# Stick-breaking attention in a hybrid encoder layer: other steps for the head projections, their low parts behind the softplus, and the second copy of the queries by ScalarE instead of a DMA

## The edit

The projections take other slots: 3 to 6 with two parts each (8 parts in 4 slots), 11 to 16 and 22 to 27 with 2, 1, 1, 1, 1, 2 parts, 33 to 36 with two parts each, and 43 to 46 for slots 3 to 6 of the next head. The high copies start one slot after the last part; the queries' second copy is a third ScalarE copy out of PSUM, in the slot after the first two (in the same slot for the tile of slot 37), and the DMA with its semaphores goes. VectorE's low parts stand behind accumulation and softplus in their slot, one in each of two slots (both in slot 38 for that tile), and wait for all three copies. The splits of the next head's weights are in slots 13 to 20 instead of 12 to 17, 21 and 22. Three logarithms of the norms count on semaphores of their own instead of a shared one (not shown).

```diff
 
 SB_LEAD = 5
 LEAD_BANK = (7, 5)
-SB_PROJECT = ((0, 2, 1), (0, 3, 11), (1, 0, 21), (1, 1, 31), (1, 2, 41))
-SB_AT = {i: [(ahead, n, i - first) for ahead, n, first in SB_PROJECT if first <= i <= first + 8] for i in range(50)}
-SB_PART = {0: (0, 1), 1: (2,), 2: (3,), 3: (4,), 4: (5,), 5: (6,), 6: (7,)}
-SB_HI, SB_LO = 7, 8
-SB_SPLIT = (12, 13, 14, 15, 16, 17, 21, 22)
+EVEN, LONG = (2, 2, 2, 2), (2, 1, 1, 1, 1, 2)
+SB_PROJECT = ((0, 2, 3, EVEN, 7, 2), (0, 3, 11, LONG, 17, 2), (1, 0, 22, LONG, 28, 2), (1, 1, 33, EVEN, 37, 1), (1, 2, 43, EVEN, 47, 2))
+SB_SPLIT = 13
 SB_MULS = [i for i, s in enumerate(SB_STEPS) if s[1] > 0]
...
-            def double_q(h, n):
-                cols = slice(n * TQ, (n + 1) * TQ)
-                sp.wait_ge(sp_act, h * 8 + (2 * n + 1))
-                sp.dma_start(sb_ma[HD:P, cols].bitcast(F32), sb_ma[0:HD, cols].bitcast(F32)).then_inc(sp_dup[n % 2], 16)
-
...
-                        double_q(h + 1, 1)
...
-                    if t < 2:
-                        double_q(h, t + 2)
-                    elif t == 2 and more:
-                        double_q(h + 1, 0)
...
-            for n in range(2):
-                double_q(0, n)
...
                 t, kb, j0 = SB_STEPS[i % N_ST]
                 if kb == 0:
                     n = i // N_ST * NT + t + 1
-                    pe.wait_ge(sp_act, h * 8 + 2 * n)
+                    pe.wait_ge(sp_act, h * 12 + 3 * n)
                     pe.wait_ge(sp_dve, h * 8 + 2 * n)
-                    pe.wait_ge(sp_dup[t % 2], h * 32 + 16 * (i // N_ST * 2 + t // 2 + 1))
                 if i >= 5:
                     pe.wait_ge(sb_w, h * N_ST + (i - 4))
...
             def sb_slot(h, i, more):
-                for ahead, n, at in SB_AT[i]:
-                    if at in SB_PART and (more or not ahead):
-                        if at == 0:
+                for ahead, n, at, parts, _, _ in SB_PROJECT:
+                    if at <= i < at + len(parts) and (more or not ahead):
+                        if i == at:
                             k = ahead * NT + n
-                            pe.wait_ge(sp_act, h * 8 + 2 * k)
+                            pe.wait_ge(sp_act, h * 12 + 3 * k)
                             pe.wait_ge(sp_dve, h * 8 + 2 * k)
-                        project(h + (C_SB + ahead), n, 7, sp_ps, SB_PART[at])
+                        project(h + (C_SB + ahead), n, 7, sp_ps, range(sum(parts[:i - at]), sum(parts[:i - at + 1])))
...
@@ -1103,7 +1087,8 @@
 
                 cols = slice(n % NT * TQ, (n % NT + 1) * TQ)
                 act.wait_ge(sp_ps, h * NT + (n + 1))
-                dst, src, scale = ((sb_ma[0:HD, cols], ps[0:HD, bank, :], HD ** -0.5), (sb_s[HD:P, cols], ps[HD:P, bank, :], 1.0))[k]
+                dst, src, scale = ((sb_ma[0:HD, cols], ps[0:HD, bank, :], HD ** -0.5), (sb_s[HD:P, cols], ps[HD:P, bank, :], 1.0),
+                                   (sb_ma[HD:P, cols], ps[0:HD, bank, :], HD ** -0.5))[k]
                 nc.scalar.activation(dst, src, ACT.Copy, scale=scale).then_inc(sp_act, 1)
...
-                for ahead, n, at in SB_AT[i]:
-                    if at == SB_HI and (more or not ahead):
-                        for k in range(2):
+                for ahead, n, _, _, stack, steps in SB_PROJECT:
+                    if stack <= i < stack + steps and (more or not ahead):
+                        for k in (0, 1, 2) if steps == 1 else (0, 1) if i == stack else (2,):
                             sb_stack_hi(h, ahead * NT + n, k)
-                for dc in range(DC):
-                    if SB_SPLIT[dc] == i:
-                        split_hi(h + (C_SB + 1), NARROW, dc, (sp_ps, h * NT + NT))
+                if SB_SPLIT <= i < SB_SPLIT + DC:
+                    split_hi(h + (C_SB + 1), NARROW, i - SB_SPLIT, (sp_ps, h * NT + NT))
 
             act.wait_ge(trig_out, 32)
             for q in range(2):
                 act.wait_ge(vg_out[q], 1 + 32 * 4 * (N_V + N_G))
             for n in range(2):
-                for k in range(2):
+                for k in range(3):
                     sb_stack_hi(0, n, k, LEAD_BANK[n])
...
             def sb_stack_lo(h, n, k, bank=7):
 
                 cols = slice(n % NT * TQ, (n % NT + 1) * TQ)
-                dve.wait_ge(sp_act, h * 8 + (2 * n + 2))
...
             def sb_slot(h, i, more):
-                for ahead, n, at in SB_AT[i]:
-                    if at == SB_LO and (more or not ahead):
-                        for k in range(2):
-                            sb_stack_lo(h, ahead * NT + n, k)
                 if i >= 5:
                     sb_add(h, i - 5)
                 if 1 <= i and (more or i <= N_ST):
                     sb_softplus(h, i - 1)
-                for dc in range(DC):
-                    if SB_SPLIT[dc] == i - 1:
-                        split_lo(h + (C_SB + 1), NARROW, dc)
+                for ahead, n, _, _, stack, steps in SB_PROJECT:
+                    if stack < i <= stack + steps and (more or not ahead):
+                        for k in (0, 1) if steps == 1 else (i - stack - 1,):
+                            sb_stack_lo(h, ahead * NT + n, k)
+                if SB_SPLIT < i <= SB_SPLIT + DC:
+                    split_lo(h + (C_SB + 1), NARROW, i - SB_SPLIT - 1)
...
```

More of the change, by code:

```diff
@@ L289, in build @@
         x_in = [sem(f"x_in{u}") for u in range(4)]
-        x_sq, x_var, x_y0, x_nr, h_rows, rs_ln = (sem(n) for n in ("x_sq", "x_var", "x_y0", "x_nr", "h_rows", "rs_ln"))
+        x_sq, x_var, x_ln, x_y0, x_nr, h_rows = (sem(n) for n in ("x_sq", "x_var", "x_ln", "x_y0", "x_nr", "h_rows"))
         ht_ps, ht_hi_ok, ht_lo_ok = sem("ht_ps"), sem("ht_hi_ok"), sem("ht_lo_ok")
@@ L296, in build @@
         sp_ps, sp_act, sp_dve = sem("sp_ps"), sem("sp_act"), sem("sp_dve")
-        sp_dup = [sem("sp_dup0"), sem("sp_dup1")]
         sb_z, sb_e, sb_ln, sb_sp, sb_hi, sb_lo, sb_cum, sb_w, sb_o, sb_acc, sb_ch = (
@@ L301, in build @@
         sb_v, sb_yout = [sem("sb_v0"), sem("sb_v1")], [sem("sb_yout0"), sem("sb_yout1")]
-        mm_in, mm_sq, mm_var, mm_ch, mm_y0, mm_h, mm_ps, mm_hi, mm_lo, mm_kv, mm_ka, mm_kd = (
-            sem("mm_" + n) for n in ("in", "sq", "var", "ch", "y0", "h", "ps", "hi", "lo", "kv", "ka", "kd"))
+        mm_in, mm_sq, mm_var, mm_ch, mm_ln, mm_y0, mm_h, mm_ps, mm_hi, mm_lo, mm_kv, mm_ka, mm_kd = (
+            sem("mm_" + n) for n in ("in", "sq", "var", "ch", "ln", "y0", "h", "ps", "hi", "lo", "kv", "ka", "kd"))
         mk_in, mk_hi, mk_lo = sem("mk_in"), sem("mk_hi"), sem("mk_lo")
@@ L325, in build @@
         o_in = [sem(f"o_in{u}") for u in range(4)]
-        o_yg, o_tps, o_thi, o_tlo, o_ps, o_sq, o_ch, o_var, o_y0, o_nr, o_n, o_fin = (
-            sem("o_" + n) for n in ("yg", "tps", "thi", "tlo", "ps", "sq", "ch", "var", "y0", "nr", "n", "fin"))
+        o_yg, o_tps, o_thi, o_tlo, o_ps, o_sq, o_ch, o_var, o_ln, o_y0, o_nr, o_n, o_fin = (
+            sem("o_" + n) for n in ("yg", "tps", "thi", "tlo", "ps", "sq", "ch", "var", "ln", "y0", "nr", "n", "fin"))
         block = ctx.enter_context(nc.Block())
@@ L784, in x_exchange @@
                 pe.matmul(ps[:, X_PAIRED, :], rotperm[:], ring[:, X_SRC, :], start=True, stop=True).then_inc(df_px, 1)
-            pe.wait_ge(sp_act, 8 * SB_H)
+            pe.wait_ge(sp_act, 12 * SB_H)
             pe.wait_ge(sp_dve, 8 * SB_H)
@@ L966, in split_hi, with rsqrt_of @@
                 nc.scalar.activation(w_hi(cols, dc), raw(cols, dc), ACT.Copy).then_inc(w_hi_ok, 1)
-            def rsqrt_of(var, ln, y0, var_ok, n, before, y0_ok):
+            def rsqrt_of(var, ln, y0, var_ok, n, ln_ok, y0_ok):
                 act.wait_ge(var_ok, n)
-                nc.scalar.activation(ln, var, ACT.Ln).then_inc(rs_ln, 1)
-                act.wait_ge(rs_ln, before + n)
+                nc.scalar.activation(ln, var, ACT.Ln).then_inc(ln_ok, 1)
+                act.wait_ge(ln_ok, n)
                 nc.scalar.activation(y0, ln, ACT.Exp, scale=-0.5).then_inc(y0_ok, 1)
@@ L999, in _ @@
                     t = i - 1
-                    rsqrt_of(norm_col(1, t), norm_col(2, t), norm_col(3, t), x_var, t + 1, 0, x_y0)
+                    rsqrt_of(norm_col(1, t), norm_col(2, t), norm_col(3, t), x_var, t + 1, x_ln, x_y0)
                 if 3 <= i < SB + 3:
@@ L1053, in gates @@
                         for q in range(2):
-                            rsqrt_of(col(1, q), col(2, q), col(3, q), mm_var, q + 1, SB, mm_y0)
+                            rsqrt_of(col(1, q), col(2, q), col(3, q), mm_var, q + 1, mm_ln, mm_y0)
                     if b == 7 and cols == NARROW:
@@ L1293, in out_square @@
                                          accum_out=col(g, u)).then_inc(o_sq, 1)
-                rsqrt_of(col(2, u), col(3, u), col(4, u), o_var, i + 1, SB + 2, o_y0)
+                rsqrt_of(col(2, u), col(3, u), col(4, u), o_var, i + 1, o_ln, o_y0)
             for i in range(SB):
@@ L1481, in sb_stack_lo @@
                 cols = slice(n % NT * TQ, (n % NT + 1) * TQ)
-                dve.wait_ge(sp_act, h * 8 + (2 * n + 2))
```

(1 more changed line is left out.)

## The computation

```python
def reference(x, mem, positions, w_in, w_mem_kv, w_out, g_pre, g_post, g_mem, g_subln, df_lambda):
    h = _rmsnorm(x, g_pre[layer])                 # (1, 2048, 1024)
    proj = h @ w_in[layer]
    sb_q, sb_k, sb_v, sb_g, df_q, df_k, df_v, df_g, m_q, m_g = _split_proj(proj)
    y_sb = _stick_breaking(q, k, v) * silu(sb_g)  # 8 heads x 64
    y_df = _diff_attention(...) * silu(df_g)      # 4 heads
    y_m = softmax(mq @ mk.T * scale) @ mv * silu(m_g)
    y = jnp.concatenate([y_sb, y_df, y_m], axis=-1) @ w_out[layer]
    return x + _rmsnorm(y, g_post[layer])

def _stick_breaking(q, k, v):                     # for each block of 128 queries
    z = einsum('bqhd,bkhd->bhqk', qb, k) * scale
    strict = key_idx[None, :] < q_idx[:, None]
    log_1mb = where(strict, log_sigmoid(-z), 0.0)
    between = cumsum(log_1mb, axis=3, reverse=True) - log_1mb
    w = where(strict, exp(log_sigmoid(z) + between), 0.0)
    return einsum('bhqk,bkhd->bqhd', w, v)
```

## The kernel as it stood

| what | value |
|---|---|
| time, median of 3 (lowest to highest) | 1884.81 us (1881.46 to 1886.26) |
| time of the profiled execution | 1886.26 us |
| its span in the trace | 1884.5 us |
| TensorE busy | 1785.1 us, 95% |
| TensorE weight loads | 1525.9 us, 81% |
| VectorE busy | 1254.9 us, 67% |
| ScalarE busy | 1059.4 us, 56% |
| GpSimd busy | 608.1 us, 32% |

### Its profile

The page is one execution under the profiler, slowest core; times in us unless marked ns, Lnnn a source line. Parts: engine busy times, 40 slices in busy tenths (PEclk is TensorE's granted clock), DMA queues, the critical chain, the costliest instruction groups (busy, mean ns, idle before and its releaser), DMA issues.

```text
span 1884.5 us, 34073 instructions
## 1 busy us (share of the span) xinstructions
PE 1785.1 (95%) x11424; PEld 1525.9 (81%) x11424; DVE 1254.9 (67%) x2639; ACT 1059.4 (56%) x2346; POOL 608.1 (32%) x563
## 2 busy tenths in 40 slices
PE   5999999899999999999999999999499999999998
PEld 5999999878888888888888887777377667778886
DVE  6713888768788887778787854344377777754553
ACT  6421112267776676767676643344399999972221
POOL 0000000035454554545555421101057666760000
PEclk9999999999999999999999899999599999999999
DMA  6423223210101010110101013324900414036532
GB/s 220 120 70 112 72 68 112 62 26 13 36 11 33 11 33 11 33 24 21 33 13 36 11 37 122 110 87 114 217 1 29 99 41 84 8 119 230 179 134 79
DMA packets 124464, 135.32 MB, mean 72 GB/s; under 512 B 82512, under 2 KB 95440, under 8 KB 122960
## 3 DMA queue, kind: packets, MB, share of 16 engines
q1 hardware_dynamic: 123744, 130.42, 24.3%
q0 software_dynamic: 624, 3.67, 0.8%
HBM read 87.92 MB, written 41.94 MB: 69 GB/s over the span
## 4 chain that ended last, share of the span: by engine, by line
PE 71%; ACT 10%; DVE 8%; issue 6%; POOL 2%; DMA 2%; SPq 0%; ACTq 0%; DVEq 0%; POOLq 0%
PE ps L715 9%; PE ps L668 6%; PE ps L669 6%; PE ps L670 6%; PE ps L701 5%; PE ps L651 4%; PE ps L653 4%; PE ps L652 4%; PE ps L917 3%; PE ps L919 3%; PE ps L918 3%; ACT p L1201 3%; PE ps L886 3%; PE ps L690 3%; PE ps L689 3%
## 5 line engine op out<-in xcount | busy, mean ns | idle before, releaser
L1699 POOL TENSOR_TENSOR ring_r<-ring,sp_hi 128x512 fp32r<-128x512 f32 (+1 forms) x320 | 360.6, 1127 | 383.6 <-DVE sp_hi L1460 383.6
L715 PEld LDWEIGHTS ps<-v,ring 128*128 128x128 f32 x2176 | 287.0, 193 | 46.6 <-DVE acc L1477 16.1
L715 PE MATMUL ps<-v,ring 128*128 128x65 f32 x2176 | 284.7, 270 | 15.6 <-DVE acc L1477 8.9
L1088 ACT ACTIVATE ring<-ps 128x512 f32<-128x512 f32 (+1 forms) x320 | 171.1, 535 | 193.3 <-PE ps L690 108.5
L651 PE MATMUL ps<-w_hl,ht_hi 128*128 128x256 f32 x768 | 213.6, 278 | 0.7 <-DVE w_hl L1304 0.6
L652 PE MATMUL ps<-w_hl,ht_hi 128*128 128x256 f32 x768 | 213.3, 278 | 0.0
L653 PE MATMUL ps<-w_hl,ht_lo 128*128 128x256 f32 x768 | 213.3, 278 | 0.0
L1579 DVE TENSOR_REDUCE small<-ps 128x1 f32<-128x1024 f32 (+4 forms) x192 | 169.0, 907 | 60.4 <-PE ps L847 49.1
L1457 DVE SCALAR_TENSOR_TENSOR ring<-ring,ps 128x512 f32<-128x512 f32 (+1 forms) x320 | 192.1, 600 | 21.6 <-ACT ring L1093 18.4
L668 PE MATMUL ps<-ht_hi,w_hl 128*128 128x512 f32 x448 | 201.2, 449 | 3.2 <-DVE sb_s L1487 2.3
L1729 POOL TENSOR_TENSOR p<-p 128x1024 f32<-128x1024 f32 (+4 forms) x96 | 165.3, 1735 | 116.7 <-ACT p L1210 116.7
(11 more groups left out here) (200 smaller groups left out, 3771.3 us busy)
## 6 DMA issues: line engine op xcount, KB each, us to landing
xb<-in_x SPq DMA_DIRECT2D x16, 512.0 KB, 4.0
gate_scr<-ring SPq DMA_DIRECT2D x64, 128.0 KB, 1.8
cs<-rot_scr SPq DMA_DIRECT2D x32, 256.0 KB, 3.9
gb<-gate_scr SPq DMA_DIRECT2D x16, 512.0 KB, 3.7
yb<-y_scr SPq DMA_DIRECT2D x16, 512.0 KB, 4.6
xr<-in_x SPq DMA_DIRECT2D x16, 512.0 KB, 4.3
out_y<-ob SPq DMA_DIRECT2D x16, 512.0 KB, 2.9
w_raw<-in_w_narrow SPq DMA_DIRECT2D x15, 512.0 KB, 4.3
```

What stands on the lines that cost most here:

```text
L715: mm = pe.matmul(ps[:, 4 + i % 2, j * (HD + 1):(j + 1) * (HD + 1)], ring[:, 4 + i % 2, j * P:(j + 1) * P], v1[:, kb, :], start=True, stop= ...
L1699: nc.gpsimd.tensor_tensor(ring_r[:, i % 4, j0 * P:], ring[:, i % 4, j0 * P:], sp_hi[:, i % 4, j0 * P:].bitcast(F32), ALU.subtract).then_in ...
```

## Forecast, written ahead of the run

The prediction took TensorE as the bound, busy 97.97 of 100 us, with only its waits for VectorE's accumulation to win: 1884.8 - 5 (some 15 stackings at 0.35 us) = 1880 us, range 1867 to 1891.

## Measured

Run time went up by 2.9%.

| | before | after |
|---|---|---|
| time, median (lowest to highest) | 1885.53 us (1881.46 to 1888.07) | 1940.60 us (1940.18 to 1940.75) |
| span of the profiled execution | 1884.5 us | 1935.0 us |
| busy TensorE, VectorE, ScalarE | 1785.1, 1254.9, 1059.4 us | 1816.6, 1261.6, 1072.6 us |
| one head of the loop (mean of heads 2 to 7) | 90.2 us | 97.3 us |

The ratio is 1.0289 (1.0272 to 1.0306): slower by 55 us. The head's length is the distance between score matmuls of the same step of two heads. The profiled executions differ by 50.5 us in span, and in them the seven heads of the loop take 679.0 instead of 631.6 us, 47 us more, so nearly all of it lies in the stick-breaking stage.

The account below looks back on a forecast made before the run.

Parts of the forecast that it names:

- the third copy of 584 ns is off the path: Stick-breaking stage: a third ScalarE copy for each of 32 tiles, 18.7 us, costs no time with ScalarE busy 71%.
- sum of a bare step for VectorE: Steps without projection part: VectorE needs 1.81 us, 80% of a 2.26 us mean step, leaving nothing beside TensorE's 1.83 us.
- The step on the bare stretches: 20 of 40 steps lack projection parts, where 12 did; the wait stays where splits or diagonal blocks fall into longer stretches.
- the other side: Longer bare stretches starve TensorE by 0.4 us more at each of 30 stackings, giving 1897 us; chance of slower 0.22.
- full clock throughout: Stick-breaking stage: TensorE busy 97.97 of 100 us at full clock, so only its idle time can be won.
- The gain of 5 us from VectorE's order: Low parts behind the softplus: the value matmuls' wait for accumulation goes at some 15 of 30 stackings, 0.35 us each.
- TensorE's work stayed the same: Stick-breaking stage: TensorE does the same work, but in fewer steps.
- The DMA copy was off the path: The queries' copy DMA, removed by the change, has steps to spare.

## Afterwards

### Why the prediction was wrong

**The main cause.** The loss of 55 us is work of ScalarE and VectorE, added or moved, in stretches in which TensorE has only bare steps (steps without a projection part, 1.83 us each), and there are 20 such steps of 40 now, where there were 12. It has three parts, taken in this order, each a run on the chip: with the low parts moved behind the softplus alone the kernel took 1885.6 us; with the new projection slots on top (and the low parts spread over two slots), 1903.8 us (+18); with the new slots of the weight splits on top, 1917.1 us (+13); with the third ScalarE copy on top, which is the changed kernel, 1940.6 us (+23.5). The third copy is the largest, and it cost 18 to 32 us in every other setting tried: alone in the kernel before 1907.5 us against 1884.4 us, ratio 1.0112 (1.0090 to 1.0135); in the old slots with the low parts behind 1917.7 us against 1885.6 us; in the new projection slots with the old splits 1922.2 us against 1903.8 us. The shares of the others depend on the order: with third copy, low parts behind and old splits, the kernel took 1917.7 us with the old projection slots (all three copies in one slot) and 1922.2 us with the new ones, so there the slots are worth only 4 us.

**The step that failed first: the third copy of 584 ns is off the path, as ScalarE is busy only 71%.** That is a mean over slots with different limits. The copies stand in bare steps, where the kernel before already had ScalarE busy 3.93 of 4 us and where VectorE waits for them. Its window at the copies (length, busy PE, PEld, DVE, ACT, POOL, clock, DMA share, GB/s) and its timeline in the bare steps behind them:

```profile
537.00:541.00 4.00, 4.00 (x26) 3.22 (x24) 2.49 (x4) 3.93 (x8) 2.16 (x2) 1.00 0.32 66
```

```profile
541.22 0.63 ACT L1093 ACTIVATE ring<-ring 128x512 f32<-128x512 f32 x1
...
542.70 0.65 ACT L1093 ACTIVATE ring<-ring 128x512 f32<-128x512 f32 x1
...
543.35 0.68 DVE L1457 SCALAR_TENSOR_TENSOR ring<-ring,ps 128x512 f32<-128x512 f32 x1
...
545.20 0.68 DVE L1457 SCALAR_TENSOR_TENSOR ring<-ring,ps 128x512 f32<-128x512 f32 x1
```

From logarithm to logarithm without a pause ScalarE takes 1.48 us for a bare step; the recorded durations of 0.60 to 0.63 us of its three operations overlap, so their sum of 1.83 us is too much. That leaves 0.35 us of TensorE's 1.83 us, and a copy takes ScalarE 0.61 us before the next one starts. VectorE takes 1.85 us from softplus to softplus, 0.02 us more than TensorE, so what VectorE loses in such a stretch by waiting for ScalarE it cannot make up there. With the third copy alone VectorE's waits for ScalarE rose from 22.7 to 33.6 us in 400 us, and TensorE's value matmuls waited 19.6 instead of 8.6 us for VectorE's accumulation, which stands behind the low parts, and these wait for all three copies (1.52 instead of 0.91 us). TensorE's idle time rose from 2.0 to 4.4 us a head, by what four copies of 0.588 us take. With the low parts behind the softplus the third copy cost no less, so the accumulation's place is not what made it dear: VectorE's wait for ScalarE's logarithm grew from 22.8 to 33.1 us instead. The prediction did its sum of a bare step for VectorE (1.81 us) and not for ScalarE and the waits between the two. The low parts read only what the first two copies write; what the third copy costs where they wait for these two alone was not run. The Trainium skill, in "Perfetto Trace Analysis", section "Identifying the Most-Contended Engine", has the engine with the highest occupancy optimized first, and judges TensorE's headroom by its weight loads. Over 500 to 600 us of the kernel before the trace agrees that this is TensorE, with 84.54 us of weight loads beside VectorE's 80.37 and ScalarE's 70.64 us; in the 4 us at the copies ScalarE had 3.93 us beside 3.22 us of weight loads.

**The step on the bare stretches was mis-sized.** The prediction let a wait stay as it is where splits (of the next head's weights into high and low halves) or diagonal blocks fall into them, and had the starving of TensorE only as the other side, with 0.4 us at each of 30 stackings (the copies and low parts of one projected tile) and 1897 us as its time. Slots 17 to 22, which take five bare steps (three before), a stacking and four of the eight splits (three before), went from 11.5 to 15.7 us a head; the other three stretches together lost 3.1 us. From the steps above an estimate of ScalarE's side: five bare steps leave it 1.75 us, while three copies of 0.61 us and four splits of 0.20 us (from start to next start) take 2.6 us. Undoing the splits' slots alone gave 1922.2 us; giving one tile its old seven projection slots back, so that this stretch is one step shorter, gave 1919.9 us. The splits were named and given no price: they cost 13 us without the third copy and 18 us with it.

**The step missing altogether: TensorE's clock.** The prediction took full clock throughout. In three windows of 4 us in that stretch TensorE was busy 4.00, 3.50 and 2.90 us; at the end of the third the granted clock fell to 0.50, 1.2 GHz instead of 2.4 GHz, for 6.8 us, and with the stretch full again it went back to 1.00. From the second head on it fell once a head, for 6.8 and 3.4 us in turn: 34 us in the seven heads of the loop, where the kernel before has 3.4 us. Projection matmuls then start 0.43 instead of 0.23 us apart, so, as an estimate, a little under half of that time is lost: 2.4 us a head. Idle time of TensorE rose from 2.2 to 4.6 us in 100 us, which is another 2.5 us a head. The remaining 2 us of the 7.1 us were not separated; waits inside modelled matmul times may be in them. The half clock came with the waits: 0 us in the seven heads with the low parts behind alone, 6.8 us with the new projection slots on top, 20.5 us with the new splits on top, 34 us with the third copy on top. By the same estimate 3, 6 and 6 us of the three parts of the loss are the clock's. With the old splits in the changed kernel the half clock was gone from the third head on, and a head took 94.6 us. The Trainium skill, in "TensorE: Matmul & The Clock Gate", section "What's actually happening", says that the gate sets the clock by how busy TensorE has been recently; the windows agree, and the longest single wait before the fall was 0.92 us.

**The gain of 5 us from VectorE's order did not come in the old slots.** Moving both low parts behind the softplus took away the 17 waits for the accumulation (8.6 us in 400 us) and brought 17 waits for PSUM bank 7 (7.7 us) and 8 for ScalarE's weights (2.9 us): 1885.6 us, no difference. Only with the new slots, where four slots lie between stacking and the next projection, is there a gain: the new slots with DMA and low parts ahead took 1927.8 us, with them behind 1917.1 us. That pair also differs in how the low parts are spread over two slots.

**What held.** TensorE's work stayed the same (3264 matmul records in heads 2 to 7 of both kernels), and what moved was its waits. The DMA copy was off the path, as the prediction had it: with it put back in the changed kernel the time fell by 23.5 us. That VectorE has nothing to spare in a bare step (1.81 us of 1.83 us by the prediction, 1.85 us in the timeline) held too, but a loss was not drawn from it.

### What to carry to other kernels

Before moving work to an engine, look at its timeline in the shortest step of the engine that sets the pace, not at its mean: ScalarE at 71% had 0.35 us of room in a bare step, less than the copy takes, and VectorE, which waits for it, had none. Take the distance from start to start, as durations can overlap. Filler work on the pacing engine (here the projection parts) is what gives the others time to catch up, so keep it spread and put extra work of the others beside it, not into the gaps. Here a DMA with steps to spare, replaced by an operation on a busy engine, turned a free transfer into 0.59 us on the path.

### What was unexpected of the hardware

TensorE's granted clock fell to half in the stage although no single wait before it was longer than 0.92 us; 2.90 of 4 us busy preceded it. With the third copy alone in the kernel before, a wait of 1.03 us with 2.97 of 4 us busy left it at 1.00. Eight splits of 0.3 us on ScalarE, with their halves on VectorE, moved by a few slots, decided whether it fell: 97.3 us a head with the half clock, 94.6 us without, at nearly the same idle time of TensorE (4.6 and 4.4 us a head).

Neighbouring operations of ScalarE overlap in the trace: three with durations of 0.60 to 0.63 us took 1.48 us from start to start.
